# Unsplit fp32 gate and up products on two column tiles, with three expert slots, in a mixture-of-experts encoder block

## The edit

- Gate and up are plain fp32 products: gate writes partitions 0 to 63 of a bank, up writes 64 to 127, on two column tiles with the same stationary rows.
- The copies that split weights and rows are gone; ScalarE has Silu and two copies for each expert, VectorE a product and two copies.
- One ring of nine 2 MB buffers holds three experts. Each matrix is loaded in halves, and each half is freed when TensorE has used it.
- A partition holds four neighbouring rows of w_down (halves of 8 KB each) in place of rows 128 apart; the transposes of the hidden rows take every fourth column.
- The w_down product of an expert follows its own gate and up, not those of the next. The rows of the next expert are transposed in between.
- Buffers of the mixer are moved into the ring, h2 has two buffers in place of four, and parts of experts 1 and 2 are loaded while the output projection and the router run.

```diff
-UNITS = 4
-UC = NC // UNITS
-RING = 4
+SLOTS = 3
+UNIT = NC * FE
...
-        gu_raw, gu_raw_r = sb_both("gu_raw", [P, 4, NC * FE])
-        dn_raw, dn_raw_r = sb_both("dn_raw", [P, 2, NF * D])
+        ring, ring_r = sb_both("ring", [P, 3 * SLOTS, UNIT])
...
+            def load_gate_up(e, s, h):
+                cs = slice(h * UNIT // 2, (h + 1) * UNIT // 2)
+                for k, w in ((GATE, w_gate), (UP, w_up)):
...
+                    sp.dma_start(ring[:, 3 * s + k, cs], src[:, cs]).then_inc(gu_in[s][h], 16)
+            def load_down(e, s, h):
+                src = (w_down[bass.ds(e, 1)].rearrange("o (p c) d -> (o p) (c d)", c=NF)
...
+                sp.dma_start(ring[:, 3 * s + DOWN, cs], src[:, cs]).then_inc(dn_in[s][h], 16)
...
             sp.dma_start(resid[:, :, :], x).then_inc(x_in, 16)
+            load_whole(1, 1, GATE)
...
             sp.wait_ge(o_done, 2 * NT)
-            load_gate_up(1, 1, 1)
-            sp.wait_ge(h2_stored, 16 * NT)
-            sp.wait_ge(h2T_ps, 2 * NT)
-            load_down(1, 1)
+            load_down(1, 1, 0)
+            load_down(1, 1, 1)
+            load_whole(2, 2, GATE)
+            for b in range(2):
+                sp.wait_ge(h2_stored[b], 16 * NT // 2)
             sp.wait_ge(logits, NT)
-            sp.wait_ge(gathered[0], 16)
-            load_gate_up(1, 1, 0)
+            load_whole(1, 1, UP)
+            load_whole(2, 2, UP)
+            load_down(2, 2, 0)
+            load_down(2, 2, 1)
+            sp.dma_start(g_fin, g_final.partition_broadcast(P)).then_inc(gf_in, 16)
+            def load_expert(e, freed, s):
+                for h in range(2):
+                    sp.wait_ge(gu_used[h], freed)
+                    load_gate_up(e, s, h)
+                for h in range(2):
+                    sp.wait_ge(dn_used[h], freed)
+                    load_down(e, s, h)
...
+            def gate_up(n, b, s, loads):
+                pe.wait_ge(xs_ready, n + 1)
+                pe.wait_ge(hid_ready, n + 1)
+                for c in range(NC):
+                    if c % 4 == 0:
+                        pe.wait_ge(gu_in[s][c // 4], 32 * loads)
+                    for k in (GATE, UP):
+                        last = pe.matmul(bank[b][k * CAP:(k + 1) * CAP, :], xs[b][:, c, :],
+                                         ring[:, 3 * s + k, c * FE:(c + 1) * FE], start=(c == 0),
+                                         stop=(c == NC - 1))
+                    if c % 4 == 3:
+                        last.then_inc(gu_used[c // 4], 1)
...
+            def pe_block(n, i_next, b, s, loads, has_next=True):
+                gate_up(n, b, s, loads)
                 if has_next:
-                    transpose_rows(i_next, 1 - s)
-                if has_prev:
-                    hid_transposes(n - 1)
-                pe.wait_ge(u_summed[s], i + 1)
-                product(n, s, 1, 2 + s)
-                if has_prev:
-                    down(n - 1, i_prev, 1 - s)
+                    transpose_rows(i_next, 1 - b)
+                hid_transposes(n)
+                down(n, b, s, loads)
...
+            def act_block(n, i, b):
+                act.wait_ge(gu_used[1], n + 1)
+                act.wait_ge(hid_ready, n + 2)
+                act.activation(g_act, bank[b][0:CAP, :], ACT.Silu).then_inc(g_act_ready, 1)
                 act.wait_ge(hidT_ps, n + 2)
-                act.wait_ge(down_done[1], n + 1)
                 act.activation(hidT[:, :, :].rearrange("p c r -> p (c r)"), bank[7][:, 0:NF * CAP], ACT.Copy
                                ).then_inc(hidT_ready, 1)
...
+            def dve_block(n, i, b, has_next=True):
                 dve.wait_ge(g_act_ready, n + 1)
+                dve.wait_ge(hidT_ps, n + 1)
+                dve.tensor_tensor(hid, bank[b][CAP:2 * CAP, :], g_act, ALU.mult).then_inc(hid_ready, 1)
                 if has_next:
+                    rows_out(n + 1, 1 - b)
```

More of the change, by code:

```diff
@@ L55 @@
 MAXPASS = T // CAP
-UNITS = 4
-UC = NC // UNITS
-RING = 4
+SLOTS = 3
+UNIT = NC * FE
+GATE, UP, DOWN = range(3)
+WP = NC * P
 EPS = 1e-6
@@ L148, in build @@
         sca_idx = sb("sca_idx", [CAP, 2], U32)
[L150 to L160, removed]
+        h_lo = ring_r[:, 3, :].rearrange("p (c t) -> p c t", c=NC)
+        h_hi = ring_r[:, 4, :].rearrange("p (c t) -> p c t", c=NC)
+        m_lo = ring_r[:, 5, :].rearrange("p (k t) -> p k t", k=NJ)
+        h_raw = ring[:, 6, :].rearrange("p (c t) -> p c t", c=NC)
+        m_hi = ring_r[:, 6, :].rearrange("p (k t) -> p k t", k=NJ)
+        in_hi = [ring_r[:, 7 + k // 4, (k % 4) * WP:(k % 4 + 1) * WP] for k in range(NC)]
+        h2p = ring[:, 4, 0:2 * D].rearrange("p (b c q) -> p b c q", b=2, c=NC)
+        h2T = ring[:, 4, 2 * D:3 * D].rearrange("p (c q) -> p c q", c=NC)
+        gffn = ring[:, 4, 3 * D:4 * D]
         tmp = resid[:, :, :].rearrange("p a (b t) -> p (a b) t", b=2)
@@ L165, in build @@
         rms_diag = tmp[:, 1, :].rearrange("p (n q) -> p n q", n=NT)
-        rms_all, rms_sq = (w_lo_f[:, RING - 1, i * T:(i + 1) * T] for i in range(2))
+        rms_all, rms_sq = (ring[:, 8, 3 * WP + i * T:3 * WP + (i + 1) * T] for i in range(2))
         v_all = w_sp_r[:, 0:4, :].rearrange("p a (b e) -> p (a b) e", e=NE)
@@ L171, in build @@
         ye = [work[0:CAP, 2 * D:3 * D], work[0:CAP, 3 * D:4 * D]]
-        g_low, u_low, g_sum, u_sum, g_act, hid = (work[0:CAP, 4 * D + i * FE:4 * D + (i + 1) * FE] for i in range(6))
-        hidT = b_sp[:, 0:2, :].rearrange("p a (b r) -> p (a b) r", r=CAP)
+        xs = [work[:, 4 * D + b * NC * CAP:4 * D + (b + 1) * NC * CAP].rearrange("p (c r) -> p c r", c=NC)
+              for b in range(2)]
+        hid_rows = work[0:CAP, 5 * D:5 * D + FE].rearrange("r (p c) -> r c p", c=NF)
+        g_act, hid = work[CAP:2 * CAP, 5 * D:5 * D + FE], work[0:CAP, 5 * D:5 * D + FE]
+        hidT = work[:, 5 * D + FE:5 * D + FE + NF * CAP].rearrange("p (c r) -> p c r", c=NF)
+        g_fin = work[:, 6 * D:7 * D]
         sq_dump = zc[:, 0:T].bitcast(mybir.dt.bfloat16)
-        in_hi = [w_hi[:, k, :] for k in range(RING)] + [w_lo[:, k, :] for k in range(RING)]
         in_raw = [arena[:, k, :] for k in range(KINDS)] + [b_sp[:, :, :].rearrange("p a b -> p (a b)")]
@@ L198, in build @@
         w_in_in = [sem(f"w_in_in{k}") for k in range(KINDS + 1)]
-        gu_in = [sem(f"gu_in{k}") for k in range(4)]
-        dn_in = [sem(f"dn_in{k}") for k in range(4)]
+        gu_in = [[sem(f"gu_in{s}{h}") for h in range(2)] for s in range(SLOTS)]
+        dn_in = [[sem(f"dn_in{s}{h}") for h in range(2)] for s in range(SLOTS)]
         consts = sem("consts")
@@ L218, in build @@
              "merged_done"))
-        o_done, x2_ready, ssq_ready, msq_ready, rst_ready, h2_ready, h2_stored = (sem(n) for n in
-            ("o_done", "x2_ready", "ssq_ready", "msq_ready", "rst_ready", "h2_ready", "h2_stored"))
+        o_done, x2_ready, ssq_ready, msq_ready, rst_ready, h2_ready = (sem(n) for n in
+            ("o_done", "x2_ready", "ssq_ready", "msq_ready", "rst_ready", "h2_ready"))
+        h2_stored = [sem(f"h2_stored{b}") for b in range(2)]
         h2T_ps, h2T_ready, logits, gexp_done, e2_done, member_ready, prefix_done = (sem(n) for n in
@@ L228, in build @@
         scattered = [sem(f"scattered{s}") for s in range(2)]
[L229 to L239, removed]
+        xT_done, xs_ready, g_act_ready, hid_ready, hidT_ps, hidT_ready = (sem(n) for n in
+            ("xT_done", "xs_ready", "g_act_ready", "hid_ready", "hidT_ps", "hidT_ready"))
+        gu_used = [sem(f"gu_used{h}") for h in range(2)]
+        dn_used = [sem(f"dn_used{h}") for h in range(2)]
         ye_ready = [sem(f"ye_ready{h}") for h in range(2)]
-        ye_free = [sem(f"ye_free{s}") for s in range(2)]
+        ye_free = [sem(f"ye_free{b}") for b in range(2)]
         pass_closed = sem("pass_closed")
@@ L272, in _, with load_whole @@
             sp.dma_start(wr[:, :, NG:NG + NE], w_re.rearrange("(p c) g -> p c g", c=NC)).then_inc(wr_in, 16)
[L274 to L286, removed]
+            def load_gate_up(e, s, h):
+                cs = slice(h * UNIT // 2, (h + 1) * UNIT // 2)
+                for k, w in ((GATE, w_gate), (UP, w_up)):
+                    src = (w[bass.ds(e, 1)].rearrange("o (p c) f -> (o p) (c f)", c=NC)
+                           if not isinstance(e, int) else w[e].rearrange("(p c) f -> p (c f)", c=NC))
+                    sp.dma_start(ring[:, 3 * s + k, cs], src[:, cs]).then_inc(gu_in[s][h], 16)
+            def load_down(e, s, h):
+                src = (w_down[bass.ds(e, 1)].rearrange("o (p c) d -> (o p) (c d)", c=NF)
+                       if not isinstance(e, int) else w_down[e].rearrange("(p c) d -> p (c d)", c=NF))
+                cs = slice(h * UNIT // 2, (h + 1) * UNIT // 2)
+                sp.dma_start(ring[:, 3 * s + DOWN, cs], src[:, cs]).then_inc(dn_in[s][h], 16)
+            def load_whole(e, s, k):
+                w = (w_gate, w_up)[k][e].rearrange("(p c) f -> p (c f)", c=NC)
+                for h in range(2):
```

(150 more changed lines are left out.)

141 lines of the change are left out of this document (31 added, 110 removed).

## What the kernel has to compute

```python
h = _rmsnorm(x, g_mix[l]); proj = h @ w_in[l]        # 1024 x 7168
...
x = x + merged @ w_out[l]
h2 = _rmsnorm(x, g_ffn[l])
# router: top group of 8, then top 2 of its 8 experts; each expert gets its tokens
def expert_block(args):
    xe, e = args
    hid = jax.nn.silu(xe @ w_gate[e]) * (xe @ w_up[e])   # w_gate, w_up: 1024 x 512
    return hid @ w_down[e]                                # w_down: 512 x 1024
# rows are weighted by the router's gate, added to x, and a last RMSNorm follows
```

## Baseline

| what | value |
|---|---|
| time, median of 3 runs | 1450.84 us (1450.58 to 1451.16) |
| the profiled execution | 1451.17 us, span 1449.5 us |
| busy: TensorE, VectorE, ScalarE, GpSimd | 87%, 73%, 58%, 26% of the span |
| moved by DMA | 459.82 MB, mean 317 GB/s over the span |
| VectorE, low parts of the weights (L1128) | 597.3 us busy, 512 instructions |
| ScalarE, high parts of the weights (L826) | 505.6 us busy, 512 instructions |
| TensorE, gate and up matmuls (L662) | 459.2 + 412.5 us busy, 2048 instructions |
| chain that ended last | 53% DMA, 27% TensorE, 8% VectorE |

### One profiled run, no edit

One profiled execution on the slowest core, in us unless ns is written; L12 is line 12 of the kernel. 1 busy time (PEld: TensorE's weight loads), 2 busy tenths in 40 slices (PEclk: granted clock), 3 DMA queues, 4 the chain that ended last, 5 costly groups with the idle time before them and its releaser, 6 DMA issues.

```text
span 1449.5 us, 19191 instructions
## 1 busy us (share of the span) xinstructions
PE 1259.7 (87%) x5606; PEld 798.2 (55%) x5606; DVE 1056.8 (73%) x1369; ACT 843.2 (58%) x1073; POOL 376.4 (26%) x290
## 2 busy tenths in 40 slices
PE   7999999999759988888888888888889888888880
PEld 6888888888646444444444544444444544444440
DVE  5755555554769888777777887887887887788774
ACT  6333322332268677676667766776776776676651
POOL 0000000000035423323333343333233234334321
PEclk9999999999879999999999999999999999999995
DMA  8532323333369999999999999999999999999954
GB/s 288 216 99 87 101 87 94 95 103 129 144 221 393 412 409 418 411 405 409 405 408 415 415 411 420 413 416 416 405 412 413 403 413 408 406 401 416 407 193 175
DMA packets 73809, 459.82 MB, mean 317 GB/s; under 512 B 11200, under 2 KB 11200, under 8 KB 57280
## 3 DMA queue, kind: packets, MB, share of 16 engines
q1 hardware_dynamic: 68512, 451.23, 78.8%
q0 software_dynamic: 5280, 8.40, 1.7%
HBM read 453.63 MB, written 10.81 MB: 320 GB/s over the span
## 4 chain that ended last, share of the span: by engine, by line
DMA 53%; PE 27%; DVE 8%; issue 6%; ACT 4%; POOL 1%; SPq 0%; DVEq 0%; ACTq 0%; POOLq 0%
DMA gu_raw<-in_w_gate 52%; PE bank L513 14%; PE y_ps L513 6%; DVE w_lo_r L1128 5%; PE bank L585 3%; ACT w_hi L826 2%; PE bank L662 2%; ACT arena L860 1%; PE y_ps L686 1%; PE bank L530 0%; PE bank L607 0%; DMA gu_raw<-in_xT 0%; DVE resid L1205 0%; DMA gu_raw<-y_rows 0%; POOL rst L497 0%
## 5 line engine op out<-in xcount | busy, mean ns | idle before, releaser
L1128 DVE TENSOR_TENSOR w_lo_r<-gu_raw,w_hi 128x1024 fp32r<-128x1024 f32 x512 | 597.3, 1216 | 191.3 <-ACT w_hi L826 191.2
L826 ACT ACTIVATE w_hi<-gu_raw 128x1024 fp32r<-128x1024 f32 x512 | 505.6, 1046 | 281.4 <-DMA gu_raw<-in_w_gate 258.3
L662 PE MATMUL bank<-w_hi,xs 128*128 128x512 f32 x1024 | 459.2, 448 | 122.8 <-DVE w_lo_r L1128 120.6
L662 PE MATMUL bank<-w_lo_r,xs 128*128 128x512 f32 x1024 | 412.5, 403 | 0.0
L436 POOL DMA_INDIRECT y_rows<-arena,sca_idx x64 | 254.9, 3983 | 564.7 <-issue 503.5
L662 PEld LDWEIGHTS bank<-w_hi,xs 128*128 128x128 f32 x1024 | 197.1, 193 | 336.8 <-DVE w_lo_r L1128 185.9
L686 PE MATMUL y_ps<-dn_raw,b_sp 128*64 128x512 f32 x1024 | 233.8, 598 | 0.7 <-ACT b_sp L837 0.7
L662 PEld LDWEIGHTS bank<-w_lo_r,xs 128*128 128x128 f32 x1024 | 198.4, 194 | 26.6
L686 PEld LDWEIGHTS y_ps<-dn_raw,b_sp 128*64 128x64 f32 x1024 | 68.0, 136 | 133.3 <-issue 132.4
L513 PE MATMUL bank<-dn_raw_r,arena_r 128*128 128x512 f32 x320 | 125.4, 392 | 0.0
L513 PE MATMUL bank<-dn_raw_r,w_hi 128*128 128x512 f32 x256 | 102.2, 399 | 9.3 <-DVE gu_raw_r L909 9.3
(11 more groups left out here) (174 smaller groups left out, 1281.2 us busy)
## 6 DMA issues: line engine op xcount, KB each, us to landing
gu_raw<-in_w_gate SPq DMA_DIRECT2D x64, 2048.0 KB, 25.1
gu_raw<-in_w_up SPq DMA_DIRECT2D x64, 2048.0 KB, 24.5
dn_raw<-in_w_down SPq DMA_DIRECT2D x128, 1024.0 KB, 23.0
arena<-in_w_in SPq DMA_DIRECT2D x56, 512.0 KB, 3.6
gu_raw<-y_rows SPq DMA_DIRECT2D x4, 1024.0 KB, 7.9
arena<-in_w_out SPq DMA_DIRECT2D x7, 512.0 KB, 3.2
gu_raw<-in_xT SPq DMA_DIRECT2D x4, 512.0 KB, 6.9
resid<-in_x SPq DMA_DIRECT2D x1, 2048.0 KB, 7.6
```

What stands on the lines that cost most here:

```text
L662: last = pe.matmul(bank[b], xs[:, s, u * UC + c, :], part[:, k % RING, c * FE:(c + 1) * FE], start=(u == 0 and c == 0 and part is w_hi), s ...
L826: act.activation(w_hi[:, k % RING, :], gu_raw[:, 2 * s + half, u * UC * FE:(u + 1) * UC * FE], ACT.Copy).then_inc(hi_done, 1)
L1128: dve.tensor_tensor(w_lo[:, k % RING, :], gu_raw[:, 2 * s + half, u * UC * FE:(u + 1) * UC * FE], w_hi[:, k % RING, :].bitcast(F32), ALU.s ...
```

## Forecast, written ahead of the run

Weight loads were taken to bound the expert stage: last byte near 1378 us, half a w_down group to near 1380 us, then the final 36 us, forecast as 1418 us (33 us off), 8 times in 10 between 1400 and 1448 us.

## On the chip

Change in run time: -1.0%.

The changed kernel took 1434.74 us (median of 4 executions, 1433.74 to 1436.57) against 1450.71 us for the kernel before. The ratio is 0.9896 with an interval of 0.9881 to 0.9912: faster by 1.0%, or 16 us.

The account below looks back on a forecast made before the run.

Parts of the forecast that it names:

- The loads set the pace before, at 15.7 us an expert: Expert stage: weight loads, not TensorE, set the pace; 6.29 MB at about 400 GB/s, kept at 15.7 us per expert.
- TensorE's chain is 13.6 us an expert: Expert stage: gate/up 7.2 us, Silu through copy about 2.8 us, w_down 3.67 us; about 13.6 us, under the loads' 15.7 us.
- One such fall per expert gives 15.3 us and stays hidden: TensorE's clock falling in the gap before w_down loses about 1.7 us; two falls give 17 us and about 1540 us.
- The idle DMA time is filled before the experts, and that gives the gain: Before the experts: a gate matrix resident by 386 us and 10 MB following fill idle DMA time; 33 us come off.
- The last weights land near 1378 us, half a w_down group follows, and 1418 us are reached: Stage end: 394 MB in 983 us plus about 9 us idle; TensorE's expert work ends near 1380 us, before 1413 us.
- the 2 us of the sum: Stage end: half a w_down group, from the last byte near 1378 us to TensorE's end near 1380 us.
- The final 36 us stay: After the expert stage: the remaining work keeps its 36 us.

## Review

### Why the prediction was partly right and the size wrong

The time lay inside the range and the direction was right, but 16 us came off where 33 were forecast. The main cause: in the changed kernel TensorE's own chain sets the time, at 15.31 us an expert, of which 2.0 us are table loads of ScalarE and falls of TensorE's clock. With half of the bytes loaded it took 1433.87 us, as with all of them (1434.74 us); with half of the bytes, small extra matmuls in TensorE's gaps and 4 table loads in place of 32 it took 1321.6 us.

- **The loads set the pace before, at 15.7 us an expert.** Right, as far as the trace tells: ScalarE waited 213.6 us for gate loads between 600 and 1350 us, and 53% of the chain that ended last were DMA. The kernel before wasn't run with fewer bytes. The two issues that the prediction read are 15.9 us apart and not 15.7 (1349.69 and 1365.55 us), but 15.7 us is what an expert took, from 711 to 1355 us, in the kernel with both of TensorE's losses taken away, where it waits for loads. The move of the same bytes at the same rate was right too: 416 against 415 GB/s from 800 to 1000 us. No gain from longer runs of w_down shows in the rate; that part wasn't tried alone.
- **TensorE's chain is 13.6 us an expert.** Nearly right for an undisturbed expert: 13.27 us, of which gate and up took 7.0, the gap 2.8 and w_down 3.5. (Twice the 3.67 us that it started from is 7.3 and not 7.2.) It is wrong as a mean, as two terms come on top. ScalarE's loop of two experts loads its table on each turn: 1.28 us every second expert, 0.64 us on average. And the clock: the remaining 15.31 - 13.27 - 0.64 = 1.40 us are mostly w_down groups of 5.2 to 6.3 us in place of 3.65. With small extra matmuls in the gaps the clock rose from 0.89 to 0.98 and an expert took 14.06 us before the loads held it; with 4 table loads in place of 32, an expert without a fall of the clock took 13.24 us.
- **"One such fall per expert gives 15.3 us and stays hidden."** This is the step that failed. The 15.3 us were met (15.31), but partly by luck: they were forecast as 13.6 + 1.7 and came about as 13.27 + 1.40 + 0.64, the last for table loads that nobody had foreseen. One fall costs 1.7 us, as forecast (a w_down group of 5.35 in place of 3.65 us), but one group in four has none and one in four loses 2.6 us. The row that the prediction read shows 1 us at 0.50; the windows around it bear out some 3 us. And the 15.3 us weren't hidden. They were compared with the 15.7 us of the loads, turn by turn, and the lead of the loads was left out: nearly three experts lie ready when TensorE starts, so TensorE, though the faster of the two by 0.4 us an expert, ends after them. To end at 1380 us from a start at 414 us, it would have needed 15.1 us an expert. At 15.31 us, 64 experts take 980 us and end near 1394 us; they ended at 1396.5.
- **The idle DMA time is filled before the experts, and that gives the gain.** The loads did end earlier: before, the last halves of w_down were issued only at 1392.5 and 1392.9 us and landed by 1405 us; after, they were issued at 1354.7 and 1355.2 us and landed by about 1385 us, 20 us earlier. But it wasn't they that ended last. With the third slot's 6 MB loaded 16 to 18 us later the kernel took 1435.35 us, the same within the intervals.
- **The last weights land near 1378 us, half a w_down group follows, and 1418 us are reached.** The floor that the loads set is higher, and this step would have missed by 8 us even without TensorE's losses. With the gaps filled and the table loads cut the kernel took 1426.15 us. The second half of the last up landed at 1377.8 us there, and half of gate and up, the gap and a whole w_down group followed, 10.1 us in place of the 2 us of the sum, to 1387.9 us. Two reasons show: the last halves of up and w_down land within some 5 us of each other, and the loads don't run at the full rate to their end. In the changed kernel the rate fell after 1366 us from about 415 to 342 GB/s (the mean from 1360 to 1370 us), then 134, then 19.
- **The final 36 us stay.** Right: 36.4 before, 36.3 after.

So the 16 us are the difference between a stage of 999 us, held by loads and by what hung on them, and one of 983 us, held by TensorE. Before, 23.2 us passed from the landing of the last gate load to the end of the experts (1389.8 to 1413.1 us), with splits on ScalarE and VectorE among them. How much of the 16 us comes from the splits that are gone, how much from the third slot and how much from the new order stays open, as no run changes one of them alone. In the middle of the stage taking 667 us of work from VectorE and 564 us from ScalarE left TensorE about as busy as it was (174.8 of 200 us before, 173.8 after).

### What to carry to other kernels

When a chain of work is set against a second limit that runs ahead of it, compare the ends of the two and not one turn of each: a lead of two or three tiles turns a chain that looks hidden into the one that sets the end. Work that sits back to back in a chain (product, Silu, transposes, second product) costs not only its latency but also the clock of the matmuls behind the gap; look at the mean duration of one same-shaped matmul (793 against 598 ns) and at the clock in windows of 1 us. In a loop, look for a table load on each turn in front of ScalarE's first function; unrolling the loop sixteen times left 4 of 32. The kernel before had a Silu on each turn too, but ran a whole expert, with its Silu, ahead of the loop, and had one load; that this is the reason wasn't tried.

The Trainium skill, page "ScalarE: Activation LUTs", section "What ACT_TABLE_LOAD costs", gives 1283 ns for the load and about 1380 ns more for a drain, for every switch to a different set of functions. The load took 1283 ns here, which agrees. A further drain doesn't show: TensorE's wait grew from 0.89 to 2.18 us, by 1.29 us. Whether these loads switched to another set no trace tells.

### What the runs showed of the hardware that was not expected

- Work without use made the kernel faster: twelve matmuls of 256 columns in each expert's gaps brought 7 us, at a clock of 0.98 in place of 0.89. The longest single wait of TensorE that the changed kernel shows after its start is 2.2 us, and its clock fell all the same.
- A DMA share of 1.01 didn't mean that the loads set the time. The changed kernel showed it through the stage while TensorE waited for no load, and lost nothing when it fell to 0.69. The limit was near all the same: with TensorE's losses taken away the loads held the kernel at 1426.15 us.
- The loads ran out slowly. The last ones were issued by 1355 us and landed 28 to 30 us later, and from 1366 us the traffic thinned out over 20 us (342, 134, 19 GB/s in windows of 10 us, at a DMA share of 0.84, 0.32 and 0.06). The Trainium skill, page "DMA: Bandwidth & Descriptors", section "Two DMAs through the same engine are not ordered", says that nothing orders DMAs across the 16 engines. The trace agrees with that as far as it goes; it doesn't show which engines were late, or why.
- Half of the columns, in runs of 4 KB in place of 8 KB, made 215 GB/s at a share of 0.69, which would be 312 GB/s for a full share, where 8 KB runs made 411 to 416 at 1.01. The kernel before loaded a third of its weights in runs of 4 KB and reached 410 to 415 GB/s. What makes the difference stays open.
